# Page loads of the attention cache moved ahead of a gate weight block, and one decode state update moved ahead of the last prompt half

**Profiler page.** The page is one execution under the profiler, slowest core; times in us unless marked ns, Lnnn a source line. Parts: engine busy times, 40 slices in busy tenths (PEclk is TensorE's granted clock), DMA queues, the critical chain, the costliest instruction groups (busy, mean ns, idle before and its releaser), DMA issues. The chain is left out here.

```text
span 2166.3 us, 30067 instructions
## 1 busy us (share of the span) xinstructions
PE 1685.4 (78%) x10898; PEld 856.2 (40%) x10898; DVE 1441.3 (67%) x3600; ACT 486.6 (22%) x1409; POOL 661.9 (31%) x614
## 2 busy tenths in 40 slices
PE   7998888887787656666799988888777766666666
PEld 6887666532333111111178876664333321111111
DVE  3556443768778878878736544437787788787786
ACT  2245211221121121111222632112112112111112
POOL 0011000344444454544201010004444444445442
PEclk9999999987888676666799999998778886666667
DMA  5468597899999999999855676979999999999997
GB/s 199 156 203 307 188 352 268 360 396 421 417 413 421 414 416 421 418 410 421 337 176 166 200 275 239 364 265 376 370 421 404 421 421 409 421 421 417 413 419 296
DMA packets 187648, 749.04 MB, mean 346 GB/s; under 512 B 16611, under 2 KB 74444, under 8 KB 116434
## 3 DMA queue, kind: packets, MB, share of 16 engines
q0 software_dynamic: 84640, 588.54, 66.7%
q1 hardware_dynamic: 102850, 158.48, 21.2%
HBM read 735.63 MB, written 11.52 MB: 345 GB/s over the span
## 5 line engine op out<-in xcount | busy, mean ns | idle before, releaser
L1188 PE MATMUL ps<-arena 64*64 64x512 f32 x4096 | 747.9, 829 | 388.0 <-DVE arena L1761 384.1
L2368 POOL DMA_INDIRECT arena<-in_peer_uv,arena x528 | 614.1, 1163 | 800.1 <-PE ps L1188 656.6
L1752 DVE CUSTOM_DVE_ANT_0 arena<-arena,h 128x1024 f32<-128x1024 f32 x512 | 627.2, 1225 | 241.3 <-DMA arena<-in_peer_uv,arena 232.9
L1188 PEld LDWEIGHTS ps<-arena 64*64 64x64 f32 x4096 | 139.5, 165 | 940.6 <-DVE arena L1761 885.7
L562 PE MATMUL ps<-ht_tok,wring 128*128 128x264 f32 (+1 forms) x1536 | 371.2, 400 | 12.5 <-DMA wring<-in_w_in 12.4
L562 PEld LDWEIGHTS ps<-ht_tok,wring 128*128 128x128 f32 x1536 | 296.5, 197 | 86.3 <-issue 17.3
L2108 ACT ACTIVATE arena<-arena 128x1 f32<-128x1 f32 x528 | 105.1, 203 | 969.5 <-DVE arena L1752 957.5
L1761 DVE TENSOR_SCALAR arena<-consts,arena 128x64 f32<-128x64 f32 (+1 forms) x528 | 164.0, 311 | 31.0 <-ACT arena L2108 30.7
L562 PE MATMUL ps<-arena,wring 128*128 128x264 f32 x256 | 60.0, 388 | 0.0
L2347 POOL DMA_DIRECT2D nrow<-in_norm_ffn x2 | 1.1, 536 | 192.7 <-PE ps L571 192.7
L562 PE MATMUL ps<-arena,gate 128*128 128x256 f32 x256 | 58.9, 382 | 0.0
(11 more groups left out here) (365 smaller groups left out, 1789.1 us busy)
## 6 DMA issues: line engine op xcount, KB each, us to landing
arena<-in_pages SPq DMA_DIRECT2D x256, 272.0 KB, 5.7
wring<-in_w_in SPq DMA_DIRECT2D x38, 1024.0 KB, 5.6
arena<-in_peer_uv,arena POOLq DMA_INDIRECT x528
h<-in_state_ssm POOLq DMA_DIRECT2D x16, 512.0 KB, 5.3
out<-h POOLq DMA_DIRECT2D x16, 512.0 KB, 6.5
wring<-in_w_ssm_proj SPq DMA_DIRECT2D x8, 1024.0 KB, 5.3
arena<-in_w_out SPq DMA_DIRECT2D x8, 1024.0 KB, 7.7
wring<-in_peer_wq SPq DMA_DIRECT2D x8, 1024.0 KB, 9.5
```

Source lines behind the costliest of these rows:

```text
L1188: last = pe.matmul(ps[to:to + 64, SUM_BANK[t] + i, :], diag[rows, n % DIAGS, 0:64], ring[rows, HOME[n % RING], cols], start=n in TILE_FIRS ...
L1752: dve.tensor_tensor_reduce(ring[:, HOME[k], 0:D_MODEL], ring[:, HOME[k], 0:D_MODEL], tokens, 1.0, 0.0, ALU.mult, ALU.add, dots[:, column(n ...
L2368: pool.indirect_dma_start(ring[:, HOME[k], :], None, table, bass.IndirectOffsetOnAxis(ap=idx[:, TOPK * u + j:TOPK * u + j + 1], axis=0)).t ...
```

**Old kernel.**

| what | before |
|---|---|
| median of three runs | 2167.89 us (2166.19 to 2173.43) |
| the profiled execution's own time | 2167.89 us |
| its span | 2166.3 us |
| TensorE (PE) busy | 1685.4 us, 78% |
| VectorE (DVE) busy | 1441.3 us, 67% |
| ScalarE (ACT) busy | 486.6 us, 22% |
| page loads (272 KB each), issue to landing | 256, median 5.7 us |
| `w_in` blocks (1 MB each), issue to landing | 38, median 5.6 us |

**Reference program.**

```python
h = rmsnorm(x, norm_mix)
proj = h @ w_in
gate_a, gate_b, z, xbc, dt_raw, c_q, c_kv, kr_raw = jnp.split(proj, SPLIT_POINTS, axis=-1)
ya, h_new, conv_new = ssd_branch(z, xbc, dt_raw, h0, conv_prev, ...)
yb, lat_new, kr_new = mla_branch(c_q, c_kv, kr_raw, pos, past_lat, past_kr, ...)
ga = jax.nn.sigmoid(gate_a + b_gate[:D_MODEL])
gb = jax.nn.sigmoid(gate_b + b_gate[D_MODEL:])
x = x + (ga * ya + gb * yb) @ w_out
x = x + peer(rmsnorm(x, norm_ffn), peer_wq, peer_keys, peer_u, peer_v)
...
# the state of a sample (one token), inside ssd_branch
def step(h, inp):
    dec, st = inp
    return dec[..., None, None] * h + st, h
```

**Change tried.** On VectorE the update of sample 3 moves ahead of `y_diag(1, 1)` and `y_off(1)`, and with them ahead of the signal `el_used`. On SyncE the wait for `el_used`, the reading of the first page numbers and the first four page loads move ahead of `GATE_B` block 2; of the other four pages of that half, two come behind block 2 and two behind block 3, where four stood behind each.

```diff
@@ VectorE
                     y_diag(1, 0)
                     y_off(0)
+                    sample_state(3)
                     y_diag(1, 1)
                     y_off(1)
                     dve.nop().then_inc(sem("el_used"), 1)
-                    for s in range(3, SAMPLES):
+                    for s in range(4, SAMPLES):
                         sample_state(s)
                     dve.nop().then_inc(sem("ys_ready"), 1)
@@ SyncE
                     block_of(w_in, GATE_B, 0)
                     block_of(w_in, GATE_B, 1)
+                    sp.wait_ge(sem("el_used"), 1)
                     numbers = half_numbers(0)
+                    half_pages(0, numbers, range(0, 2))
+                    half_pages(0, numbers, range(2, 4))
                     block_of(w_in, GATE_B, 2)
-                    sp.wait_ge(sem("el_used"), 1)
-                    half_pages(0, numbers, range(0, 4))
+                    half_pages(0, numbers, range(4, 6))
                     block_of(w_in, GATE_B, 3)
-                    half_pages(0, numbers, range(4, 8))
+                    half_pages(0, numbers, range(6, 8))
                     half_pages(1, half_numbers(1))
                     block_of(w_ssm, 0, 0)
```

**Outcome.** The edit cost 0.52% of the run time.

| | before | after |
|---|---|---|
| median | 2166.39 us (2155.56 to 2173.72, 20 runs) | 2177.44 us (2167.92 to 2182.24, 20 runs) |
| span of the profiled execution | 2166.3 us | 2172.6 us |

The ratio after to before is 1.0052, with a 95% interval of 1.004 to 1.0064. That is 8.7 to 13.9 us slower, about 11 us.

The account below looks back on a forecast made before the run. TensorE's wait for gate weight blocks was taken as the bound. Later issue and landing of block 2, then block 3, cost 5 to 8 us a layer, 10 to 16 in two, likeliest about 13: 2180.5 us, range 2172 to 2190.

Parts of the forecast that it names:

- That the gates are on the path: TensorE's last gate products wait for weights (1.26 and 3.88 us), then run nearly gapless, so a later block delays the layer.
- pages which land sooner buy nothing: Earlier page landings gain nothing, since TensorE reads the first pages only after the gates and the query products.
- The signal: On VectorE, moved sample 3 waits for its term until 176.79; `el_used`, now at 176.21, comes near 184.0.
- The page numbers: SyncE's reading of them costs about 2.7 us; with four pages of 0.59 us, block 2 issues near 189.1, not 181.0.
- The landing of block 2: From issue to TensorE 7 to 9 us, against 7.2 before; its products start near 197 instead of 188.25.
- Block 3: It lands 7 to 10 us after issue, against 10.4; products start between 204.5 and 207.5 instead of at 199.51.
- The clock: On TensorE, longer idle time may slow block 2's products too, as block 3's are now: 9.05 us against 7.39.
- The other side: Block 3 lands in under 6 us, its products' clock recovers, time stays near 2171 us; chance of the same 0.13.

**Why the prediction was right.**

The prediction was 2180.5 us (2172 to 2190), slower by about 13 us; measured were 2177.44 us and 8.7 to 13.9 us slower. Its mechanism holds, but three of its terms were mis-sized, and their errors partly cancelled; that the time lies so near is in part luck. "The stage" is, in what follows, the stretch of TensorE from the start of gate block 0's products to the start of the query products (35.82 us in the first layer before, 43.17 after), and positions in it are counted from its start. The prediction expected 5 to 8 us more for it in each layer.

**Main cause.** SyncE issues gate weight block 2 behind a wait for VectorE's signal and behind four pages, and the moved sample update makes that signal come 8.0 us later in the stage (10.4 us after the products of gate block 0 begin, instead of 2.4). Block 2 therefore went out 5.75 us later and took 13.35 us to reach TensorE instead of 7.77. TensorE idled 12.59 us in one piece where it had idled 1.26 + 3.88 us. The stage grew by 7.35 and 7.14 us in the two layers. It takes both parts: the moved sample alone measured 0.9981 of before (0.996 to 1.0002), and the new issue order alone 0.9982 (0.9968 to 0.9997), the latter with a shorter stage in both layers.

**That the gates are on the path: right.** The prediction held that TensorE waits for weights here and has no slack behind. The query products start 7.35 us later in the stage, and TensorE goes on as before: from there to block 0's products of the second layer it took 1033.83 us before and 1033.52 after. The same two numbers bear out that pages which land sooner buy nothing.

**The signal: right.** The prediction said that the moved sample can't start before its term comes, and that the prompt half then ends 7.8 us later. The sample waited 3.92 us, and the signal came 8.0 us later. Its absolute place was read wrongly by about 1.2 us: the signal fires when the last multiplication begins, not when it ends.

**The page numbers: mis-sized.** The prediction put their reading at 2.7 us, from twelve page issues that took 9.78 us against four that took 2.35. The reading is 0.73 us in the kernel after; in the kernel before, the reading among those twelve issues took 0.53 us, and single page issues were held up: two took 1.3 us each and two others 0.71 and 0.63, against the usual 0.33. The prediction also took the issue of block 2 before at 181.0, where its row ends; it begins at 180.48. With the misread signal this made the issue 8.1 us later where 5.75 was measured.

**The landing of block 2: mis-sized the other way.** The prediction took the 7.2 us of before (7.77 from the start of the issue) and allowed 7 to 9. It was 13.35 us. The prediction counted the pages but left out that GpSimd stores and loads 0.5 MB states at the same time, 2.10 MB of them during this landing against 1.08 before. From 187 to 188.5 us their queue had 67.8% of the engines' time and that of pages and weights 24.0%. With block 2 issued ahead of the pages, and nothing else changed, it took 5.9 us, the stage was 4.0 and 3.4 us longer than before instead of 7.35 and 7.14, and the kernel measured 1.0014 of before (1.0001 to 1.0026). In that kernel the states' queue moved nothing until the block had landed, so it does not part pages from states. With the new issue order alone, where the pages had landed at about the time that block 2 went out and 2.11 MB of states moved beside it, it took 10.2 us; so both seem to count, and how much each does is open. The Trainium skill, in "DMA: Bandwidth & Descriptors", section "Queues, rings and completion order", says that each DMA engine goes round-robin between the queues with work, one packet at a time. This trace agrees in that both queues progress at once, with 100 and 81 packets in that stretch; the counts are not always near (129 and 518 from 188.5 to 192 us), and the shares of 67.8% and 24.0% of the engines' time were not even.

**Block 3: mis-sized.** The prediction gave it 7 to 10 us from issue to landing, and so a second gap; it put the 10.4 us of before down to the twelve pages behind it and expected only two to follow closely now. Ten followed at once (from 199.60 us). The block still landed in 5.6 us after its issue at 198.81, as the median `w_in` block does, and was there before TensorE wanted it. What was absent is the states' traffic: GpSimd's queue moved nothing during this landing and 1.43 MB during that of before; that this is the cause is argued and not shown by a run of its own. VectorE updated no state from 189.6 to 206.0 us, since ScalarE made the next term only at 203.47, behind block 2's late products. The whole 3.88 us wait of before came back. The idle time ahead of both blocks is 12.59 against 5.14 us, +7.45, about the growth of the stage.

**The clock: no term in the end.** The prediction feared slow products of block 2. They were slow, and those of block 3 recovered, so blocks 2 and 3 together took 16.34 us after and 7.39 + 9.05 = 16.44 before. The view of the stretches of the kernel after (us, then busy time of PE, PEld, DVE, ACT and POOL, granted clock, DMA share, GB/s):

```profile
184.00:190.00 6.00, 0.81 (x4) 0.36 (x2) 5.42 (x5) 0.59 (x2) 1.41 (x4) 0.79 0.97 322
190.00:198.00 8.00, 0.60 (x2) 0.50 (x2) 0.00 (x0) 0.00 (x0) 0.24 (x1) 0.50 0.92 323
198.00:206.00 8.00, 8.00 (x30) 6.54 (x29) 0.00 (x0) 2.82 (x9) 0.00 (x0) 0.80 0.75 249
```

TensorE is idle from about 185, the clock falls to 0.50, which is the 1.2 GHz level, stays there until 200, and is back at 1.00 (2.4 GHz) from 202 on, while the products run. The Trainium skill, "TensorE: Matmul & The Clock Gate", section "What's actually happening", says that an idle engine is gated to half rate; the 0.50 agrees.

**The other side: half of it happened.** The prediction's strongest way to an unchanged time was that block 3 lands in under 6 us. It did, but the slow landing of block 2 used that up.

**What stays open.** The two stages add up to 14.5 us, the runs measured 8.7 to 13.9, and the profiled executions differ by 6.3 only. In the profiled execution before, the second layer behind the gates took 886.96 us (2166.3 - 1279.34); after it took 881.26, and 877.7 to 881.4 in the three other kernels that were run. 3.4 us of that lie ahead of the expert stage (202.65 us before, 199.3 in the kernel after); in the first 51 us of it the granted clock was 0.93 in the kernel before and 1.00 in the kernel after. One profile of each kernel can't tell whether the change does this or the execution.

**What to carry to other kernels.**

An issue queue that is in order makes every wait in it a wait of all that stands behind: ahead of a load that an engine is about to need, put a wait only where its signal is surely early, and look then at what else delays the signal. Two moves that are each harmless can be costly together, so compare where the signal fires and where the queue would have been waiting anyway (here 2.4 us and 7.9 us into the stage, and 10.4 us with the sample moved). Estimate a landing from all bytes that will be under way at that moment, on every queue, and not from the landing that the same load had elsewhere.

**What the runs showed that was not expected.**

The landing of the same 1 MB block ranged from 5.6 to 13.35 us. For each kernel the table has the time from issue to landing in the first layer, then the MB that moved in that time on GpSimd's queue (the states) and on SyncE's (weights and pages):

| kernel | block 2 | block 3 |
|---|---|---|
| before | 7.77 us, 1.08 and 1.24 | 10.4 us, 1.43 and 2.62 |
| after | 13.35 us, 2.10 and 2.36 | 5.6 us, 0 and 1.38 |
| the moved sample alone | 7.3 us, 0.52 and 1.49 | 11.9 us, 2.25 and 2.43 |
| the new issue order alone | 10.2 us, 2.11 and 1.68 | 7.9 us, 0.77 and 1.89 |
| the whole change, block 2 ahead of the pages | 5.9 us, 0 and 1.27 | 12.9 us, 1.97 and 3.09 |

Within each column the landing grows with the sum of both, and the two shortest are those with nothing on the states' queue. A longer landing also counts more bytes, so the table shows what went along with it and not what caused it.

Reading eight page numbers into registers took 0.73 us here, and 0.53 as the median of the 32 readings of the kernel after. A state store moves its first packets late, and by how much varies: issued at 183.50 us in the kernel after, it had begun by 185.7; issued at 184.36 in the kernel with block 2 ahead, its queue had moved nothing by 188.6. Such a transfer meets what was issued after it.
